# First keys and values by row tiles of x, own_t's operations and the gates' bias placed anew, more raw weight buffers

**Profiler page.** One profiled execution on the slowest core, in us unless ns is written; L12 is line 12 of the kernel. 1 busy time (PEld: TensorE's weight loads), 2 busy tenths in 40 slices (PEclk: granted clock), 3 DMA queues, 4 the chain that ended last, 5 costly groups with the idle time before them and its releaser, 6 DMA issues.

```text
span 514.9 us, 7271 instructions; the slowest of 8 cores (509.3 to 514.9 us)
## 1 busy us (share of the span) xinstructions
PE 486.5 (94%) x2810; PEld 423.2 (82%) x2810; DVE 367.2 (71%) x465; ACT 284.8 (55%) x424; POOL 86.8 (17%) x64
## 2 busy tenths in 40 slices
PE   0899999999999999999999997999999999999994
PEld 0688878899888998889989986888888878888883
DVE  0879996783366525671079986989876589987992
ACT  1872353331243113752255887767777479998771
POOL 0203332252141602440122100000100001000130
PEclk9999999999999999999999998999999999999998
DMA  7984607441165514484059799999999799999961
GB/s 181 330 242 108 197 4 217 114 159 64 25 200 156 173 42 89 121 226 137 1 146 324 181 311 306 304 336 301 315 299 316 223 323 313 293 339 294 319 231 41
DMA packets 65347, 106.87 MB, mean 208 GB/s; under 512 B 3321, under 2 KB 25210, under 8 KB 65058
## 3 DMA queue, kind: packets, MB, share of 16 engines
q1 hardware_dynamic: 63874, 103.98, 67.0%
q10 hardware_dynamic: 1440, 2.45, 1.3%
HBM read 103.75 MB, written 2.66 MB: 207 GB/s over the span
## 4 chain that ended last, share of the span: by engine, by line
PE 68%; DVE 14%; issue 5%; DMA 5%; ACT 3%; SPq 2%; POOL 1%; POOLq 0%; DVEq 0%; ACTq 0%
PE bank L860 19%; PE bank L862 19%; PE bank L861 19%; DVE w_lo L1622 8%; PE transpose_banks L885 3%; DMA w_raw<-in_w_b_proj 3%; PE bank L946 2%; DMA w_raw<-in_w_in 2%; SPq L713 2%; PE score_banks L931 1%; PE score_banks L930 1%; POOL natural L841 1%; PE score_banks L860 1%; DVE x_t_squared L1687 1%; PE score_banks L862 1%
## 5 line engine op out<-in xcount | busy, mean ns | idle before, releaser
L1622 DVE TENSOR_TENSOR w_lo<-w_raw,w_hi 128x1024 fp32r<-128x1024 f32 x170 | 206.9, 1258 | 16.6 <-POOL w_hi L789 12.9
L1246 ACT ACTIVATE w_hi<-w_raw 128x1024 fp32r<-128x1024 f32 x128 | 128.6, 1053 | 20.3 <-DMA w_raw<-in_w_ff 6.1
L860 PE MATMUL bank<-w_hi,x_t_hi 128*128 128x256 f32 (+1 forms) x288 | 86.8, 301 | 0.0
L861 PE MATMUL bank<-w_lo,x_t_hi 128*128 128x256 f32 (+1 forms) x288 | 84.9, 295 | 0.0
L862 PE MATMUL bank<-w_hi,x_t_lo 128*128 128x256 f32 (+1 forms) x288 | 84.9, 295 | 0.0
L789 POOL TENSOR_SCALAR w_hi<-w_raw 128x1024 fp32r<-128x1024 f32 x38 | 46.8, 1238 | 127.5 <-PE bank L862 97.7
L860 PE MATMUL bank<-x_t_hi,w_hi 128*128 128x512 f32 x128 | 52.0, 406 | 16.7 <-DVE x_t_lo L1679 15.4
L860 PEld LDWEIGHTS bank<-w_hi,x_t_hi 128*128 128x128 f32 x288 | 55.1, 191 | 2.4 <-issue 1.1
L861 PEld LDWEIGHTS bank<-w_lo,x_t_hi 128*128 128x128 f32 x288 | 55.1, 191 | 1.6 <-issue 0.5
L862 PEld LDWEIGHTS bank<-w_hi,x_t_lo 128*128 128x128 f32 x288 | 55.1, 191 | 1.3
L1759 DVE CUSTOM_DVE_ANT_0 scores<-score_banks,bias_tile 128x1024 f32<-128x1024 f32 x16 | 19.6, 1225 | 50.4 <-PE score_banks L931 49.9
(11 more groups left out here) (217 smaller groups left out, 953.8 us busy)
## 6 DMA issues: line engine op xcount, KB each, us to landing
w_raw<-in_w_ff SPq DMA_DIRECT2D x64, 512.0 KB, 11.8
w_raw<-in_w_in SPq DMA_DIRECT2D x32, 512.0 KB, 9.6
w_raw<-in_w_gate SPq DMA_DIRECT2D x16, 512.0 KB, 10.4
w_raw<-in_w_ckv SPq DMA_DIRECT2D x16, 512.0 KB, 13.8
x_t<-in_x_keys_t SPq DMA_DIRECT2D x8, 512.0 KB, 11.8
bias_tile<-row_scratch SPq DMA_DIRECT2D x8, 512.0 KB, 6.7
w_raw<-in_w_b_proj SPq DMA_DIRECT2D x8, 512.0 KB, 13.9
w_raw<-in_w_a_proj SPq DMA_DIRECT2D x8, 512.0 KB, 13.5
```

The source lines that it names most:

```text
L860: mm(acc, ah, bh, start=start, stop=False)
L861: mm(acc, ah, bl, start=False, stop=False)
L1246: A(WH[slot][:], WR[RAW[high][0]][:], ACT.Copy).then_inc(w_hi_act, 1)
L1622: V.tensor_tensor(WL[slot][:], WR[RAW[split][0]][:], WH[slot][:].bitcast(F32), ALU.subtract).then_inc(w_lo, 1)
```

**Starting point.**

| | us |
|---|---|
| median of the three runs shown | 519.39 |
| those runs | 518.82, 519.39, 576.36 |
| the profiled execution | 516.75 |
| its span on the slowest core, core 4 | 514.9 |
| spans of cores 0, 1, 2, 3 | 509.3, 513.2, 514.1, 511.1 |
| spans of cores 5, 6, 7 | 509.8, 514.8, 514.8 |

**Reference program.**

```python
xn = rmsnorm(h, norm_mix_g)
proj = xn @ w_in                        # pool channels u, then q, k, v
y_a = multiscale_pool(u, w_pool_group, pool_scale) @ w_a_proj
y_b = diff_attention(q, k, v, rel_bias, lam, ...) @ w_b_proj   # 8 heads, two maps each
gates = sigmoid(xn @ w_gate + b_gate)
h = h + (g_a * y_a + g_b * y_b) @ w_out
h = h + cross_attention(rmsnorm(h), rmsnorm(mem), w_cq, w_ckv, w_co)
h = h + square(relu(rmsnorm(h) @ w_ff1)) @ w_ff2
return rmsnorm(h)
```

**Patch.** There are three parts.

- **The start.** x is loaded by row tiles of all 1024 tokens, 512 KB each; the first key weights come in two halves, the first behind the first row tile. High part, low part and squares are made per row tile, 1024 wide, and the squares are summed up as they come in x_rstd's place. TensorE goes by row tiles: keys of tile k for both halves of the tokens, then values of tile k - 2 for all of them, in eight banks that stay open over the eight tiles. All sums of squares come in one step before the last values. q's projection follows directly, and the first part of head 1's keys comes before head 0's scores.
- **own_t and the gates' bias.** own_t's product with x_rstd goes from the stretch before the scores to the end of head 0, and its halo factor to head 1. Head 0's gate comes before its attend. The gates' bias is loaded behind the next two weight units.
- **Raw buffers.** From head 4's scores on there are more raw buffers: one over the windows (21), two over the keys (22, 23), one over the bias tile earlier than before (18), one that the gates of head 6 may use (4), and two of the four over the values are released by the first ck step rather than by head 7's attend (12, 13).

```diff
+    for half in range(2):
+        _place(("k", 0, half), half, high=True)
+    for j in range(4):
+        _place(("v", 0, j), (2, 3, 6, 7)[j])
     first_keys(0)
-    v_job(0, 0)
-    for i in range(3):
-        _place(("bias rows", i), 5 + i)
-        _step("bias rows", i)
-    v_job(0, 1)
-    sum_squares(0)
     first_keys(1)
+    for k in range(KT):
+        first_values(k)
+        if k == 1:
+            bias_rows(0)
+            bias_rows(1)
+        if k == 2:
+            bias_rows(2)
+        if k == KT - 2:
+            _place(("x squares",), 4)
+            _step("x squares")
+        if k + 2 < KT:
+            first_keys(k + 2)
+    for half in range(2):
+        for part in range(2):
+            DONE["k", 0, half, part] = DONE["first keys", KT - 1]
+    for j in range(4):
+        DONE["v", 0, j] = DONE["first values", KT - 1]
     rstd_rows(0)
-    v_job(0, 2)
-    sum_squares(1)
-    for i in range(2):
-        _place(("q", i), 6 + i)
-    linear("q", 0)
+    _place(("q", 0), 4)
+    linear("q", 0, hi=1)
     rstd_rows(1)
-    v_job(0, 3)
-    _transposes("q heads", 0, bank=6)
-    linear("q", 1)
+    linear("q", 0, lo=1)
+    _place(("q", 1), 6)
+    linear("q", 1, hi=1)
+    _transposes("q heads", 0, bank=7)
+    linear("q", 1, lo=1)
+    k_part(1, 0, 0)
...
-            k_part(h + 1, 0, 0)
+            k_part(h + 1, 0, 0 if h else 1)
...
+        elif h == 0:
+            k_part(1, 1, 0)
+            k_part(1, 1, 1)
...
+        elif h == 0:
+            gate_steps(0)
...
 RAW_POOLS = [
     (0, 4, 0, END, None),
     (5, 2, 0, END, None),
-    (4, 1, FIRST["k", HEADS - 1], END, ("scores", 6, 0)),
+    (4, 1, FIRST["v", 3], END, ("scores", 4, 1)),
+    (21, 1, FIRST["v", 3], FIRST["mix", 0], ("scores", 4, 1)),
+    (22, 2, FIRST["u", 1], FIRST["b", 0], ("scores", HEADS - 1, 1)),
     (7, 1, FIRST["b", 1], END, ("heads", 1)),
     (8, 2, FIRST["ck", 3], END, ("merged", 1)),
-    (10, 4, FIRST["b", 0], FIRST["cv", 0] + 4, ("attend", HEADS - 1)),
+    (10, 2, FIRST["b", 0], FIRST["cv", 0] + 4, ("attend", HEADS - 1)),
+    (12, 2, FIRST["u", 3], FIRST["cv", 0] + 4, ("ck", 0, 1)),
+    (18, 1, FIRST["b", 0], FIRST["cv", 1], ("probs", HEADS - 1, 1)),
...
-    (13, 1, FIRST["q", 0], FIRST["k", 1], ("k", 0, 0, 1)),
-    (14, 1, FIRST["q", 0], FIRST["k", 1], ("k", 0, 1, 1)),
+    (13, 1, FIRST["q", 0], FIRST["k", 1], ("first keys", 4)),
+    (14, 1, FIRST["q", 0], FIRST["k", 1], ("x squares",)),
...
+            load_x(0, 1)
+            load_first_keys(0)
+            load_x(1, 2)
             load_units(1, 2)
+            load_x(2, 3)
+            load_first_keys(1)
+            load_x(3, 4)
             sp.dma_start(TABLE[:], t["bias_table"]).then_inc(table_loaded, 16)
+            load_x(4, 5)
             load_units(2, 3)
-            load_x(1)
+            load_x(5, KT)
...
-            sp.dma_start(GATE[:], t["b_gate"][0].partition_broadcast(P)).then_inc(gate_bias_loaded, 16)
             for h in range(1, HEADS):
                 loaded = split_before_bias(h - 1)
+                if h == 1:
+                    load_units(loaded, loaded + 2)
+                    loaded += 2
+                    sp.dma_start(GATE[:], t["b_gate"][0].partition_broadcast(P)).then_inc(gate_bias_loaded, 16)
...
+            first, raw = WH[SPLIT[0][0]], WR[RAW[0][0]]
+            pool.wait_ge(first_loaded, 16)
+            nc.gpsimd.tensor_scalar(first[:, 0:HALF], raw[:, 0:HALF], 1.0, 1.0, ALU.mult, ALU.mult).then_inc(first_hi, 1)
+            pool.wait_ge(w_loaded[RAW[1][0]], 16)
+            nc.gpsimd.tensor_scalar(WH[SPLIT[1][0]][:], WR[RAW[1][0]][:], 1.0, 1.0, ALU.mult, ALU.mult).then_inc(w_hi, 1)
+            pool.wait_ge(w_loaded[RAW[0][0]], 16)
+            nc.gpsimd.tensor_scalar(first[:, HALF:], raw[:, HALF:], 1.0, 1.0, ALU.mult, ALU.mult).then_inc(w_hi, 1)
+            high_parts(2, HIGH_EARLY[0])
...
+            def first_keys(k):
+                wh, wl = unit_view(WH[SPLIT[0][0]], 0), unit_view(WL[SPLIT[0][0]], 0)
+                if k == 0:
+                    pe.wait_ge(first_lo, 1)
...
+                pe.wait_ge(x_lo, k + 1)
+                for half in range(2):
+                    acc = fill(("k", 0, half)) if k == 0 else PS[half]
+                    ins = product(acc, wh[:, k, :], wl[:, k, :], XTH[:, half, k, :], XTL[:, half, k, :], k == 0, k == KT - 1)
+                ins.then_inc(tensor_done, 1)
...
             rstd_rows(0)
-            v_job(0, 2)
-            sum_squares(1)
-            half("q", 0, (XOH, XOL))
+            half("q", 0, (XOH, XOL), hi=1)
             rstd_rows(1)
-            v_job(0, 3)
+            half("q", 0, (XOH, XOL), lo=1)
+            half("q", 1, (XOH, XOL), hi=1)
             pe.wait_ge(flip_loaded, 16)
             q_heads(0)
-            half("q", 1, (XOH, XOL))
-            for h in range(HEADS - 1):
+            half("q", 1, (XOH, XOL), lo=1)
+            k_part(1, 0, 0)
+            scores(0, 0)
+            k_part(1, 0, 1)
+            scores(0, 1)
+            k_part(1, 1, 0)
+            k_part(1, 1, 1)
+            for i in range(2):
+                probs_transposes(0, i)
+            gate(0)
+            attend(0)
+            for h in range(1, HEADS - 1):
...
+            x_high(0)
+            for k in range(1, KT):
+                x_high(k)
+                x_square(k - 1)
+            x_square(KT - 1)
...
+            early_high(HIGH_EARLY[0], HIGH_EARLY[0] + 3)
+            x_roots()
+            early_high(HIGH_EARLY[0] + 3, HIGH_EARLY[1])
+            rstd_row(0)
+            v_out(0, 2, 3)
+            k_high(0, 0)
+            rstd_row(1)
+            v_out(0, 3, 4)
+            k_high(0, 1)
+            q_take(0)
             q_high(0)
+            v_out(0, 0, 2)
...
+            def x_sum(k):
+                dve.wait_ge(x_squared, k + 1)
+                if k > 1:
+                    dve.wait_ge(x_summed, k - 1)
+                V.tensor_tensor(XRSTD[:], XTSQ[0][:] if k == 1 else XRSTD[:], XTSQ[k % 3][:], ALU.add).then_inc(x_summed, 1)
...
+            first_low(0)
+            x_low(0)
+            x_low(1)
+            first_low(1)
+            x_sum(1)
+            x_low(2)
+            first_low(2)
+            split = 2
+            x_sum(2)
+            x_low(3)
+            x_sum(3)
+            x_low(4)
             for i in range(3):
                 dve.wait_ge(tensor_done, DONE["bias rows", i])
                 signal_free(V.tensor_scalar(BR[:, i * BCUT:(i + 1) * BCUT], bank_of("bias rows", i)[0:HEADS, 0:BCUT],
                                             DH ** 0.5, None, ALU.mult), "bias rows", i)
-            x_low(1, 0, KT)
-            x_norm(0)
-            x_sums(1)
-            split_for("q", 0, 1, ahead=0)
+            x_sum(4)
+            split_for("first values", 4, ahead=0)
+            for k in range(5, KT):
+                x_low(k)
+                x_sum(k)
...
+            split_for("q", 0, 1, ahead=0)
             dve.wait_ge(bias_stored, 16)
             split_for("q", 0, 2, ahead=0)
             V.tensor_tensor(XR[:], XTH[:, 1, :, own].bitcast(F32), XTL[:, 1, :, own].bitcast(F32), ALU.add).then_inc(own_t, 1)
+            x_norm()
+            split_for("q", 0, 3, ahead=0)
             k_scale(0, 0, ahead=0)
-            split_for("q", 0, 3, ahead=0)
+            split_for("q", 1, 0, ahead=0)
...
-            dve.wait_ge(own_t, 1)
-            V.tensor_tensor(XR[:], XR[:], XRSTD[:, S - XW:S].unsqueeze(1).broadcast_to([P, KT, XW]),
-                            ALU.mult).then_inc(own_t, 1)
             split_for("q", 1, 2, ahead=0)
-            dve.wait_ge(own_t, 2)
-            V.tensor_scalar(XR[:, :, 0:HALO], XR[:, :, 0:HALO], HON, None, ALU.mult).then_inc(own_t, 1)
             split_for("q", 1, 3, ahead=0)
...
+                if h == 1:
+                    dve.wait_ge(own_t, 2)
+                    V.tensor_scalar(XR[:, :, 0:HALO], XR[:, :, 0:HALO], HON, None, ALU.mult).then_inc(own_t, 1)
...
+                if h == 0:
+                    split_for("attend", 0, ahead=0)
+                    dve.wait_ge(own_t, 1)
+                    V.tensor_tensor(XR[:], XR[:], XRSTD[:, S - XW:S].unsqueeze(1).broadcast_to([P, KT, XW]),
+                                    ALU.mult).then_inc(own_t, 1)
+                head_out(h, ahead=None if h else 0)
                 if h % 2:
```

More of the change, by code:

```diff
@@ L212, in gate_steps, with first_values, bias_rows @@
             _step("gate", part, j, units=[FIRST[("gate", part, j)]])
[L214 to L220, removed]
+    def first_keys(k):
+        _step("first keys", k, units=[0])
+    def first_values(k):
+        _step("first values", k, units=[FIRST[("v", 0)] + k // 4])
+    def bias_rows(i):
+        _place(("bias rows", i), (4, 5, 4)[i])
+        _step("bias rows", i)
     def rstd_rows(half):
@@ L408 @@
 ]
-RAW_SLOTS = 21
+RAW_SLOTS = 24
 def _split_at(u):
@@ L514, in build @@
         XOL = XTL[:, 1, :, HALF - P:]
```

(44 more changed lines are left out.)

172 lines of the change are left out of this document (86 added, 86 removed).

**Estimate beforehand.** PE was taken as the bound nearly everywhere, with gains only at the start, its waits and slow matmuls. Terms -1.9 -1.3 +2.2 -1.6 = -2.6 gave 514.1 us by the profiled time, 516.8 against the median; range 510.5 to 521.5.

**Effect.** The edit saved 0.97% of the run time.

The changed kernel takes 515.66 us (median of 7 runs) against 520.97 us for the kernel before (median of 7 runs): ratio 0.9903, 95% interval 0.9876 to 0.993. Executions of 560 us and more, which both kernels have, are disturbed and left out of the ratio. The profiled execution took 515.71 us, 1.04 less than the one of before (516.75). So the change gains 0.6 to 1 per cent: the forecast was a gain of 0.5 (516.8 by 519.39).

What follows compares the result with a forecast made beforehand.

Steps and rivals of the forecast that it cites:

- The start: Up to PE's first matmul: smaller first loads of x and key weights let PE start at 13.5 us, 1.9 us gained.
- Keys and values interleaved: First row tiles: VectorE keeps ahead of PE's 4.2 us per tile; nothing lost, at most 0.3 us.
- no wait on x_t_lo but the first: Sign for the interleaving at the start: PE waits for x's low part only once, at its first matmul.
- The stretch to the first scores: From sums of squares to first scores: VectorE's list even with PE at 19.3 us, 0.5 wait left, 1.3 us gained.
- third rival: Before the first scores: POOL copies lengthen VectorE's six splits, term +2.6 instead of -1.3, total 520.7 us; chance 0.10.
- Head 0: End of head 0: own_t's product delays the split of head 2's keys, PE waits about 2 us, 2.2 us lost.
- The gates' bias: Its 1 MB load goes behind two weight units, its reader comes a head later: costed at nothing.
- The raw buffers: From 290 us on: more buffers let b and mix loads issue earlier, 1.6 us gained, bounds 0.3 and 5.0.
- About 1 us on every core: Sign for the raw buffers: PE's waits from 290 to 365 us come to about 1 us on every core.
- no wait: Sign for the raw buffers: ScalarE has no wait for b_proj loads, which are issued before attend of head 7.
- The rival that bytes set the pace: Raw buffers do nothing, earlier issue is given back: their term -0.3, total 518.1 us; chance 0.16.
- The clock between row tiles: Start: PE runs dry between tiles and works at 1.2 GHz, 4.1 us a tile, two such 525.0 us; chance 0.05.

Runs made afterwards that it cites:

- x_low_two: Changed kernel with own_t's product behind head 1's first bias_scores, plus x_low of the third row tile ahead of the first running sum: 509.30 us, ratio 0.9845.
- start_all: Changed kernel with own_t's product in head 1, x_low of first and third row tiles earlier on VectorE, first value unit in halves: 508.03 us, ratio 0.9828.
- own_back: Changed kernel with own_t's product with x_rstd back at its former place before the first scores: 511.47 us, ratio 0.9904.
- pool_hold: Changed kernel with POOL holding head 1's two gate-unit copies until PE finishes the first part of head 2's keys: 513.52 us, ratio 0.9928.
- bias_back: Changed kernel with the load of the gates' bias back ahead of head 1's two gate units: 513.09 us, ratio 0.9919.
- pools_only: Kernel before the change with only the changed kernel's new raw buffer pools: 514.40 us, ratio 0.9943.
- after_again: The changed kernel itself measured again against the kernel before, in a later comparison: 512.87 us, ratio 0.9939.

**Why the prediction was right, and where it was not.**

**The start** (-1.9; core 4 -2.9, the mean -2.1). The proportion of bytes was a fair guess for the mean and too small for the late cores: PE starts at 9.6 to 12.5 us, where it started at 10.5 to 16.3 (15.4 on core 4), and the forecast of 13.5 for core 4 came out at 12.5. The load is the term that was off: the half of the weights lands at 9.6 on core 4, not at 10.7. On core 0, that half is copied and split, and the chain ends:

```profile
9.25 0.62 POOL L860 TENSOR_SCALAR w_hi<-w_raw 128x512 fp32r<-128x512 f32 x1 [8.81 <-DMA w_raw<-in_w_in]
9.98 0.69 DVE L1872 TENSOR_TENSOR w_lo<-w_raw,w_hi 128x512 fp32r<-128x512 f32 x1 [8.57 <-POOL w_hi L860]
...
12.01 0.76 PE L912 MATMUL bank<-x_t_hi,w_hi 128*128 128x512 f32 x1 [12.01 <-DVE x_t_lo L1757]
```

From the weights' landing (9.2) to PE are 2.8 us, as the steps were summed.

**Keys and values interleaved** ("Nothing lost, at most 0.3"; "no wait on x_t_lo but the first"). This step failed. Six cores wait 0.4 to 1.4 us for the third tile, because VectorE's running sum stands in front of x_low and waits for ScalarE; core 1 waits 2.3 us for the first value weights (cores 5, 6 and 7 0.2 to 0.6), and its clock from 10 to 20 us is 0.83. The working compared PE's and VectorE's sums over a whole tile and missed the order within the first three. x_low_two shows the cause for the third tile, start_all that with the weights' half units the other goes too.

**The stretch to the first scores** (-1.3; core 4 -1.6, the mean -1.8). No wait of PE on w_lo or q_lo is left there from 25 us to the first scores. The forecast left 0.5; own_back shows why there is none: the same list with 1.36 us more costs 0.9, so it had some 0.5 to spare. The slow list of the third rival did not come: splits from 40 to 95 us take 1.32 us on average on core 4, not the 1.54 of the earlier trace rows.

**Head 0** (+2.2; core 4 +4.3). The mechanism was right and the size holds only for the early core of a pair: a wait of 1.6 where the list gave 2.0, and the stage 1.6 us longer. The 0.4 that the term added for the late subtraction is there too, on every core, but before head 1's scores, in the stage ahead of this one. For the late cores the term was mis-sized by two things that the list of 1.36, 0.29 and 1.22 leaves out: POOL's copies of the gate units beside it (product up to 2.17, split up to 1.74), and the slow clock behind the longer wait (2.4 us on core 0), which the earlier trace rows had shown to be a second price elsewhere and which was not added here. pool_hold shows the first. The gates' bias was costed at nothing, and in time that holds, but bias_back shows that its place decides which instruction collides. The Trainium skill, "SBUF — State Buffer", section "Who interferes with whom", has VectorE and GpSimd exclude each other for a whole instruction where VectorE's has two inputs in SBUF and GpSimd's reads SBUF. By that rule the product, begun at 86.06 behind a copy that ends at 87.03, would take 0.97 and 1.36, 2.33 us, an estimate; the row has 2.17, so it agrees nearly. The prediction weighed such a collision at the first scores, where no wait came of it, and not at the place where the product was moved.

**The raw buffers** (-1.6; core 4 -3.5, pools_only -2.65). Right in kind: the first b_proj unit is issued at 283.43 on core 4 instead of 288.83, with head 1's map 1 beginning at the same time in both (94.1 and 94.3).

```profile
283.43 5.29 SPq L739 DMA_DIRECT2D w_raw<-in_w_b_proj  x4
```

The size failed where the term took the mean of cores 4, 7 and 1, less about 0.9 of floor. The time is the slowest core's; on core 4 its waits and the slow clock behind them went nearly whole, down to 0.6 us. "About 1 us on every core" did not hold everywhere: in the first profile of the changed kernel core 2 still waits 2.6 us from 290 to 365 us and core 6 1.5; in pools_only and after_again every core has 0.6 to 1.0. ScalarE's waits for b_proj loads on core 4 fell from 2.5 us in two to 0.2 in one, so "no wait" held nearly. The rival that bytes set the pace is refuted by pools_only: loads issued 5 us earlier were not given back.

**The clock between row tiles.** It fell on core 1 once (0.83 from 10 to 20 us), behind the wait for the value weights and not for a row tile; that core spans 508.4 us and does not set the time.

The sum was half of what was measured in the first comparison and four fifths in the second; the signs of all four terms were right, two of its steps (the interleaving, and what lies beside the product in head 0) were not. That the sum came out as near as it did is partly luck: on core 4 the loss in head 0 was put 2.1 us too low and the three gains 3.2 us too low, and the two misses work against each other.

**What to carry to other kernels.**

Moving an operation off a full list is only a gain if the place it goes to has room, on the engine and on its neighbour: look there for what the other engine does in the same microseconds on the latest core, not on the profiled one. Where one core in each pair is late, add the terms for that core and not for a mean: here its waits went nearly whole, and the slow clock behind them with them. PE's earlier start earned nothing here until the next load and the next order behind it moved too; change them together, and look at the milestone and not at the first wait.

**What the runs showed of the hardware.**

Of two cores next to each other one is late: in the six runs of the changed kernel from 514.65 to 516.88 us the cores of a pair (0 and 1, 2 and 3, and so on) differ by 1.2 to 6.9 us, and which of them is late changes from run to run. In the profiled run of the changed kernel x's first tile lands at 4.5 us on core 1 and at 6.8 on core 0. Whether the two share the path of their loads no run here shows.

A wait of PE of 1.6 us was followed by a clock of 0.88 on one core of pool_hold and by 1.00 on its seven others; one of 2.1 us by 1.00 on core 3 of the changed kernel and by 0.88 on core 6.
